# Down weights with four neighbouring rows in a partition, gate and up columns in steps of four

### Which function is being tuned?

```python
D_MODEL = 1024; N_EXPERTS = 32; TOP_K = 2; D_EXPERT = 512
# e_w_gu: (DEPTH, N_EXPERTS, 1024, 2 * 512)   e_w_dn: (DEPTH, N_EXPERTS, 512, 1024)
def expert_block(args):
    t_blk, e = args
    xb = xt[t_blk]
    g_, u_ = jnp.split(xb @ w_gu[e], 2, axis=-1)
    return (jax.nn.silu(g_) * u_) @ w_dn[e]
```

### Which lines change?

A partition takes four neighbouring rows of an expert's down weights, one run of 16 KB in memory, where it took rows p, p + 128, p + 256 and p + 384, four runs of 4 KB. For step f, partition p then holds hidden row 4p + f. To match, quarter q of the gate and up matmuls takes every fourth column beginning with column q, where it took 128 neighbouring ones, in both layers. The down matmuls, the order of the transfers and their sizes stay as they are.

```diff
--- before.py
+++ after.py
@@ -1212,7 +1212,7 @@
             eng.dma_start(gu_w[s][:, ks, :].unsqueeze(1), src[:, bass.ds(e, 1), ks, :]).then_inc(gu_loaded[s][half], 16)
 
     def load_down(eng, layer, e, s):
-        src = e_w_dn[layer].rearrange("e (k p) n -> p e k n", p=P)
+        src = e_w_dn[layer].rearrange("e (p k) n -> p e k n", p=P)
         eng.dma_start(dn_w[s].unsqueeze(1), src[:, bass.ds(e, 1), :, :]).then_inc(dn_loaded[s], 16)
 
     @phase
@@ -1297,10 +1297,10 @@
                     for k in range(KT):
                         if k % (KT // 2) == 0:
                             pe.wait_ge(gu_loaded[s][2 * k // KT], (i + layer * N_OF[s] + 1) * 16)
-                        w = gu_w[s][:, k, :].rearrange("p (h n) -> p h n", h=2)
+                        w = gu_w[s][:, k, :].rearrange("p (h n q) -> p h n q", h=2, q=4)
                         lhs = xT[:, (k % 2) * P + (k // 2) * B:(k % 2) * P + (k // 2) * B + B]
                         for q in range(4):
-                            last = pe.matmul(bank[1][32 * q:32 * q + 32, 0:256], lhs, w[:, :, q * P:(q + 1) * P],
+                            last = pe.matmul(bank[1][32 * q:32 * q + 32, 0:256], lhs, w[:, :, :, q],
                                              start=(k == 0), stop=(k == KT - 1), skip_group_check=True)
                     last.then_inc(gu_mm, 1)
                     gather(t + 1)
```

### What did one profiled run look like?

One profiled execution on the slowest core, in us unless ns is written; L12 is line 12 of the kernel. 1 busy time (PEld: TensorE's weight loads), 2 busy tenths in 40 slices (PEclk: granted clock), 3 DMA queues, 4 the chain that ended last, 5 costly groups with the idle time before them and its releaser, 6 DMA issues. The chain is left out here.

```text
span 1720.9 us, 35447 instructions
## 1 busy us (share of the span) xinstructions
PE 1322.8 (77%) x14204; PEld 857.1 (50%) x14205; DVE 664.7 (39%) x1746; ACT 405.1 (24%) x756; POOL 81.1 (5%) x99
## 2 busy tenths in 40 slices
PE   3899997887799987878863598976778696766765
PEld 2577786575455544444432476645544353333333
DVE  1777625774312211111112778078542232222123
ACT  2311113422222221222212313154122121111111
POOL 1000000000000000000002004200000000000000
PEclk8999999989899999999987699997889999899899
DMA  9586217054399999999996644461469999999997
GB/s 359 191 286 245 98 50 288 6 200 190 141 412 415 417 419 418 415 416 420 416 417 237 246 147 147 147 244 34 170 270 422 420 422 423 425 421 421 421 423 292
DMA packets 112568, 514.13 MB, mean 299 GB/s; under 512 B 13845, under 2 KB 15246, under 8 KB 96126
## 3 DMA queue, kind: packets, MB, share of 16 engines
q1 hardware_dynamic: 104066, 502.77, 72.9%
q0 software_dynamic: 8240, 10.50, 1.8%
q10 hardware_dynamic: 204, 0.07, 0.0%
HBM read 497.65 MB, written 15.60 MB: 298 GB/s over the span
## 5 line engine op out<-in xcount | busy, mean ns | idle before, releaser
L1479 PE MATMUL bank<-arena 128*32 128x256 f32 x2176 | 155.5, 438 | 120.8 <-DMA arena<-in_e_w_gu_dram 113.9
L1303 PE MATMUL bank<-arena 128*32 128x256 f32 x3008 | 186.4, 400 | 70.1 <-DMA arena<-in_e_w_gu_dram 53.0
L252 PE MATMUL bank<-place_r 128*128 128x512 f32 x512 | 206.8, 404 | 14.5 <-DVE place_r L247 10.2
L253 PE MATMUL bank<-place_r 128*128 128x512 f32 x512 | 202.5, 396 | 0.0
L254 PE MATMUL bank<-place_r 128*128 128x512 f32 x512 | 202.3, 395 | 0.0
L1303 PEld LDWEIGHTS bank<-arena 128*32 128x32 f32 x3008 | 101.4, 114 | 150.5 <-DMA arena<-in_e_w_gu_dram 58.5
L1479 PEld LDWEIGHTS bank<-arena 128*32 128x32 f32 x2176 | 73.5, 123 | 197.6 <-DMA arena<-in_e_w_gu_dram 131.5
L1357 DVE TENSOR_TENSOR arena<-arena,bank 128x128 f32<-128x128 f32 x47 | 13.5, 287 | 306.9 <-ACT arena L1376 306.9
L252 PEld LDWEIGHTS bank<-place_r 128*128 128x128 f32 x512 | 98.0, 191 | 44.9 <-issue 11.4
L1550 DVE TENSOR_TENSOR arena<-arena,bank 128x128 f32<-128x128 f32 x34 | 9.8, 287 | 260.1 <-ACT arena L1581 260.1
L254 PEld LDWEIGHTS bank<-place_r 128*128 128x128 f32 x512 | 97.8, 191 | 21.3
(11 more groups left out here) (323 smaller groups left out, 1648.1 us busy)
## 6 DMA issues: line engine op xcount, KB each, us to landing
arena<-in_e_w_gu_dram SPq DMA_DIRECT2D x128, 2048.0 KB, 30.7
arena<-in_e_w_dn_dram SPq DMA_DIRECT2D x64, 2048.0 KB, 34.3
arena<-in_ada_w_dram SPq DMA_DIRECT2D x24, 2048.0 KB, 7.9
arena<-in_m_w_in_dram SPq DMA_DIRECT2D x8, 2048.0 KB, 8.4
arena<-in_d_w_in_dram SPq DMA_DIRECT2D x6, 2048.0 KB, 7.9
ys<-S SPq DMA_DIRECT2D x1, 8192.0 KB, 34.0
ys<-arena POOLq DMA_DIRECT2D x47, 128.0 KB, 9.8
arena<-in_m_w_out_dram SPq DMA_DIRECT2D x2, 2048.0 KB, 11.7
```

The costliest lines, as they stand in the source:

```text
L252: pe.matmul(to, lh, rl, start=start, stop=False)
L253: pe.matmul(to, ll, rh, start=False, stop=False)
L1303: last = pe.matmul(bank[1][32 * q:32 * q + 32, 0:256], lhs, w[:, :, q * P:(q + 1) * P], start=(k == 0), stop=(k == KT - 1), skip_group_che ...
L1479: last = pe.matmul(bank[1][32 * q:32 * q + 32, 0:256], lhs, w[:, :, q * P:(q + 1) * P], start=(k == 0), stop=(k == KT - 1), skip_group_che ...
```

### What were the times without the change?

| | us |
|---|---|
| median of three runs | 1723.58 (1723.30 to 1724.19) |
| the profiled execution's own time | 1722.49 |
| its span in the profile | 1720.9 |
| TensorE busy | 1322.8 (77%) |
| VectorE busy | 664.7 (39%) |
| ScalarE busy | 405.1 (24%) |
| gate and up transfers | 128 of 2 MB, 30.7 from issue to landing (median) |
| down transfers | 64 of 2 MB, 34.3 from issue to landing (median) |

### What was expected?

The prediction took transfers through full DMA engines to bound both expert stages: 11 us off for faster down transfers, about 1 us given back where TensorE leads, so 1723.6 - 10 = 1713.6 us; expected 1714, range 1709 to 1755.

### Did it help?

New time over old: 1.0646, so slower.

The changed kernel takes 1834.51 us (median of four runs, 1831.28 to 1834.87) against 1723.48 us before. The ratio is 1.0646, with a 95% interval of 1.0633 to 1.0658: 6.5% slower. The profiled execution spans 1833.1 us, before 1720.9, so 112.2 us have to be found.

A forecast was written before the change was run, and what follows sets the result against it.

The forecast's parts named there:

- I take it as free: Gate and up matmuls in both expert stages: moving columns stepping by 16 bytes cost nothing, or little enough for the waits behind.
- a quarter more: Both expert stages: up to this much extra per column would hide behind TensorE's waits, 53.0 us first stage, 113.9 second.
- the slow case: Gate and up matmuls: the stepped read costs half as much again, about 1759 us; any slowdown over 0.2% had chance 0.33.
- half as much again: Stepped read: 93 us in the first stage less 53 of waiting, nothing in the second; kernel about 1759 us.
- double: Stepped read at twice the cost: 133 + 42 us more over the two expert stages, kernel about 1899 us.
- The 11 us of faster down transfers: Both expert stages: 16 KB runs save 0.19 us per expert, over 58 refilled experts, off the path that sets the end.

### Why was the prediction wrong?

Forecast were 1714 us, with a range up to 1755. Measured were 1834.51, with 111.0 of the 112.2 us that the span grew by in the first expert stage.

**Main cause.** The gate and up matmuls read every fourth column, so that each 16-byte group of SBUF gives a quarter of the array one float32 in place of four. Records of 256 columns in one quarter follow each other every 0.453 us in place of 0.216, and a block's gate and up pass takes 7.43 us in place of 3.66. With the stepped columns alone, and the down weights loaded as before, the kernel took 1838.4 us, 6.9% more than before, and the first stage 577.1 us, with the whole change 577.6. With the down weights in 16 KB runs alone, records stayed at 379 ns.

**"I take it as free": the step that failed.** The prediction took the stepped read to cost nothing, or at most a quarter more, since no row showed a matmul that reads so. Nothing in the profile supported the word "free", and the prediction itself said that by the rule for 16-byte lines, cited below, the slow case would come. It was an open price on the busiest line of the stage, and it came out at 110% more: 0.453 us from one record to the next in place of 0.216. The record's own duration, 632 ns in place of 379, understates this, as records overlap.

**The 16-byte rule.** Three read patterns over the same row tell what costs: from one record to the next it is 0.453 us with columns in steps of four, 0.227 with steps of two, and 0.216 with four neighbours and then twelve skipped, as with columns side by side. A price of 1.77 ns for each 16-byte group opened gives the first two. Two float32 used in each group are nearly enough for full speed, 5% short of it. With only one quarter reading at a time (a kernel of 3146.6 us) records still came every 0.451 us, so it is not the four quarters that get in each other's way. The Trainium skill, "SBUF — State Buffer", in the section "Door 1: The DMA port swizzle", states that at least two hits in a 16-byte line are needed for full bandwidth, and that each access to a new line pays. The three numbers agree with it but for those 5%. The sentence behind it counts a stride of four float32 as free, and there the measured 0.453 us decide: it is not.

**The price of the slow case.** The prediction named this way to a slower kernel and priced it at 40 us for half as much again and at 133 + 42 us for double (1899 us is 1723.6 + 133 + 42, with no gain left in either stage). The way of reckoning, growth of busy time less the waiting for weights, was right: in the first stage 164.2 - 53.0 = 111.2 us, measured 111.0; in the second 99.5 of growth against 100.8 less waiting, measured +2.5. A pass grew by 103%, but the busy time of the first stage by 88% and of the second by 64%. Before, part of the busy time was at the lower clock (records up to 637 ns, a mean of 400 and 438 over a median of 379), and the granted clock was 0.90 to 0.98 in most stretches. After, it is 1.00 in stretches of 100 us within both stages, the upper of the two levels (1.2 and 2.4 GHz). What went wrong in this part was the chance given to this case, one third for any slower kernel, and the range, which did not reach its price.

**The 11 us of faster down transfers.** The prediction took 0.19 us off the down transfer of each refilled expert, about 5.5 us in each stage. That is there in the second stage: with the 16 KB runs alone the weights came at 429 GB/s in place of 421, and the stage shortened by 439.5 - 433.4 = 6.1 us. In the first stage it did not come. With the 16 KB runs alone and the columns read as before, that stage got 3.6 us longer, what lies between the stages 17.5 us, and the kernel 0.8% slower (1734.4 us). The stores of block results, 128 KB one at a time, were close to a second limit before: 47 stores, started 10.05 us apart in the mean, fill 462 of the stage's 467 us, and 38 of them waited for the one before to land. With the 16 KB runs they started 10.45 us apart, and ScalarE's wait for them went from 21.7 to 263.2 us. When each store was then cut to 32 KB, the stage fell from 470.2 to 443.0 us, where the bytes left out are worth 11, and the kernel to 1695.5. The prediction read the first stage as bound by the DMA engines' share and left out this chain of stores, which ran at its own limit on the same engines. In the changed kernel itself this does not show: ScalarE waits 2.6 us for stores in the loop, as TensorE's blocks, 12.4 us each in the mean, now come more slowly than the stores.

**That a store takes longer beside larger runs** is shown by the two kernels with stepped columns, where the stores start 12.4 us apart and hardly wait for each other. Times from issue to landing, first with the down weights in 16 KB runs, then in 4 KB runs:

```profile
DMA to landing us min/median/max: 3.9/10.4/10.9
```

```profile
DMA to landing us min/median/max: 3.3/8.6/10.8
```

Why it takes longer is argued, not shown: 8,192 down runs of 16 KB stand where 32,768 of 4 KB stood, and a store's small pieces may wait behind longer ones. The Trainium skill, "DMA: Bandwidth & Descriptors", in the section "Queues, rings and completion order", says that an engine takes turns between its queues packet by packet. The distances between stores of 10.05 us beside 4 KB down runs, 10.16 beside 8 KB and 10.45 beside 16 KB fit that; no run here looked at the order inside an engine.

### What carries over to other kernels?

A new layout has two sides: what the transfer gains by longer runs, the engine may lose by reading the tile in steps. Count how many of the values in each 16-byte group of SBUF a float32 matmul uses; here two of four cost 5% and one of four 110% of the time between records. And where the DMA engines look full, look at small transfers that are issued one at a time beside them: their number times the time from one to the next, compared with the stage, says whether faster weights can shorten it at all.

### What did the runs show of the hardware?

- A float32 matmul's moving columns in steps of 16 bytes took 0.451 us for each record of 256 columns with one quarter of the array reading and 0.453 with all four; side by side, with all four, 0.216 us.
- Steps of 8 bytes took 0.227 us from record to record, four neighbours in each 64 bytes 0.216 us, as much as columns side by side. Together with the 0.453 us of 16-byte steps this is 1.77 ns for each 16-byte group opened, an estimate from these traces.
- In full stretches of the second stage, where hardly anything else is moved, weight transfers ran at 421 to 423 GB/s with down runs of 4 KB, at 426 to 427 with 8 KB and at 427 to 430 with 16 KB.
- The better rate for large transfers went with slower small ones: where the 128 KB stores followed each other closely they started 10.05, 10.16 and 10.45 us apart in the mean, and where they did not they landed after 8.6 us in the median beside 4 KB down runs and after 10.4 beside 16 KB.
